# Moving the rotation tables of the state space stage from the attention stage to the second up projection, with their stores on GpSimd's own queue

### Which function is being tuned?

```python
def s5_mixer(h, w_in, log_dt, lam_re, lam_im, b_re, b_im, c_re, c_im, d_skip, w_glu, w_out):
    u = (h @ w_in).astype(f32)
    dt = jnp.exp(log_dt.astype(f32))[:, None]
    mag = jnp.exp(lam_re * dt)
    a_re = mag * jnp.cos(lam_im * dt)
    a_im = mag * jnp.sin(lam_im * dt)
    ...
    # per group of 16 channels: 64 complex states, x[t] = a * x[t-1] + bb u[t]
    # y[t] = c_re x_re[t] - c_im x_im[t]
    ...
    y = jax.nn.gelu(y + d_skip * u)
    y = y * jax.nn.sigmoid(y @ w_glu)
    return y @ w_out

def swiglu(h, w_gate, w_up, w_down):
    return (jax.nn.silu(h @ w_gate) * (h @ w_up)) @ w_down

def second_block(x, ...):
    for i in range(2):
        h = rmsnorm(x, mix_pre_gain[i])
        m = fox_mixer(h, ...) if i % 2 == 0 else s5_mixer(h, ...)
        x = x + rmsnorm(m, mix_post_gain[i])
        h = rmsnorm(x, ffn_pre_gain[i])
        x = x + rmsnorm(swiglu(h, ffn_w_gate[i], ffn_w_up[i], ffn_w_down[i]), ffn_post_gain[i])
    return x
```

### Which lines change?

The 16 calls of `turn_tables` go from between `s5_parameters` and `weight_sums` into `weight_sums`: one behind every second of its 32 transfers, which belong to the second up projection. Each table is stored by GpSimd's own DMA queue, right behind its last sum, and no longer by SyncE's queue; the semaphore that told SyncE of a finished table goes, and so do SyncE's waits for it. GpSimd still waits, ahead of table k, until the stores of all earlier ones have landed; SyncE still waits for all 16 ahead of the loads of s5.

```diff
-        turn_new_done = sem("turn_new_done")
...
-            def turn_store(n):
-                if n % 2 == 0:
-                    k = n // 2
-                    sp.wait_ge(turn_new_done, k + 1)
-                    sp.dma_start(turn_dram[k // 2][:, :, 2 * (k % 2):2 * (k % 2) + 2, :], turn_new[:, :, :, :])\
-                      .then_inc(turn_out, 16)
-
             for j in range(KT):
                 for t, part in enumerate((0, 1, 3)):
                     load_fm(S_QKG + 3 * j + t, dram["fox_in"][4 * j + part])
-                    turn_store(3 * j + t)
             for idx in range(KT):
                 load_pairs(S_FO, idx, dram["fox_out"])
-                turn_store(3 * KT + idx)
...
                     own.add(pool.tensor_tensor(t1, re[:, :, src], m_im, ALU.mult))
                     tt(t2, im[:, :, src], m_re, ALU.mult)
                     tt(im[:, :, dst], t1, t2, ALU.add)
-                pool.sem_inc(turn_new_done, 1)
+                pool.dma_start(turn_dram[k // 2][:, :, 2 * (k % 2):2 * (k % 2) + 2, :], turn_new[:, :, :, :])\
+                    .then_inc(turn_out, 16)
...
             s5_parameters()
-            for k in range(PAIRS // 2):
-                turn_tables(k)
+
             def weight_sums(start):
...
                     else:
                         pool.dma_start(v_dram[to, m], src[m], max_dma_last_dim=4 * FH * P).then_inc(v_step, 16)
+                    if t % 2:
+                        turn_tables(t // 2)
             weight_sums(S_UP2 + 2)
```

### What does the profiler show before the change?

How to read it: one execution, slowest core, us unless ns; L and a number is a source line. 1 busy time by engine, 2 the same in 40 slices (tenths; PEclk the granted TensorE clock), 3 DMA queues, 4 the chain that set the end, 5 groups by cost and what they waited for, 6 DMA issues and landing times.

```text
span 1699.4 us, 21739 instructions
## 1 busy us (share of the span) xinstructions
PE 1636.5 (96%) x8385; PEld 1355.5 (80%) x8385; DVE 1019.0 (60%) x1645; ACT 679.4 (40%) x1078; POOL 267.5 (16%) x777
## 2 busy tenths in 40 slices
PE   6489999999999999999999999999999999999997
PEld 5478888888877787778888888888878888888886
DVE  6988666686554776756333337667727633333576
ACT  4455433323344767754222222333225522222564
POOL 2011700000017777730110100000010000000000
PEclk8789999999999999999999999999999999999999
DMA  8923233334342222225787763467853223232564
GB/s 351 384 76 100 87 100 99 98 126 138 98 120 84 69 76 65 85 81 169 212 197 210 211 163 126 137 191 229 261 157 125 92 98 99 100 99 88 167 190 144
DMA packets 150521, 242.30 MB, mean 143 GB/s; under 512 B 29601, under 2 KB 112913, under 8 KB 147090
## 3 DMA queue, kind: packets, MB, share of 16 engines
q1 hardware_dynamic: 130898, 210.49, 38.8%
q0 software_dynamic: 4608, 23.07, 6.0%
q10 hardware_dynamic: 14912, 7.34, 1.6%
HBM read 223.05 MB, written 40.89 MB: 155 GB/s over the span
## 4 chain that ended last, share of the span: by engine, by line
PE 86%; DVE 6%; DMA 4%; ACT 2%; issue 1%; POOL 0%; ACTq 0%; DVEq 0%; SPq 0%
PE bank L2014 26%; PE bank L2015 26%; PE bank L2016 26%; DVE ada L1338 2%; DMA u_scratch<-us 1%; PE bank L2328 1%; PE bank L2301 1%; PE bank L2146 1%; DVE htok L1322 1%; PE bank L2457 1%; DMA raw<-in_fox_in 1%; PE bank L2054 1%; DVE w_lo L1235 1%; ACT junk_h L874 1%; DVE xt L1298 1%
## 5 line engine op out<-in xcount | busy, mean ns | idle before, releaser
L2014 PE MATMUL bank<-hh,w_hi 128*128 128x512 f32 (+1 forms) x1440 | 552.7, 384 | 5.2 <-POOL hl L2009 3.3
L2015 PE MATMUL bank<-hl,w_hi 128*128 128x512 f32 (+1 forms) x1440 | 549.2, 381 | 0.0
L2016 PE MATMUL bank<-hh,w_lo 128*128 128x512 f32 (+1 forms) x1440 | 548.9, 381 | 0.0
L806 ACT ACTIVATE w_hi<-raw 128x1024 fp32r<-128x1024 f32 (+1 forms) x282 | 293.7, 1046 | 360.5 <-DMA raw<-in_dn 115.2
L1235 DVE TENSOR_TENSOR w_lo<-raw,w_hi 128x1024 fp32r<-128x1024 f32 (+1 forms) x282 | 335.6, 1209 | 170.2 <-ACT w_hi L806 165.9
L2014 PEld LDWEIGHTS bank<-hh,w_hi 128*128 128x128 f32 x1440 | 272.3, 189 | 58.8 <-POOL hl L2009 3.7
L2016 PEld LDWEIGHTS bank<-hh,w_lo 128*128 128x128 f32 x1440 | 272.4, 189 | 51.8
L2015 PEld LDWEIGHTS bank<-hl,w_hi 128*128 128x128 f32 x1440 | 272.6, 189 | 50.6
L2014 PE MATMUL bank<-w_hi,hid 128*128 128x512 f32 x352 | 138.2, 392 | 0.0
L2016 PE MATMUL bank<-w_hi,hid 128*128 128x512 f32 x352 | 137.1, 389 | 0.0
L2015 PE MATMUL bank<-w_lo,hid 128*128 128x512 f32 x352 | 137.0, 389 | 0.0
(11 more groups left out here) (324 smaller groups left out, 2184.3 us busy)
## 6 DMA issues: line engine op xcount, KB each, us to landing
raw<-in_up SPq DMA_DIRECT2D x132, 512.0 KB, 3.3
raw<-in_dn SPq DMA_DIRECT2D x55, 512.0 KB, 4.2
ada<-in_ada_w SPq DMA_DIRECT2D x24, 1024.0 KB, 8.6
v_scratch<-in_dn POOLq DMA_DIRECT2D x24, 704.0 KB, 6.4
raw<-in_fox_in SPq DMA_DIRECT2D x32, 512.0 KB, 3.7
raw<-in_s_w SPq DMA_DIRECT2D x24, 512.0 KB, 3.8
raw<-v_scratch SPq DMA_DIRECT2D x20, 512.0 KB, 3.8
v_scratch<-v_scratch POOLq DMA_DIRECT2D x8, 704.0 KB, 5.1
```

The source lines that it names most:

```text
L806: act.activation(w_hi[:, n % RING, 0:w], raw[:, n % RING, 0:w], ACT.Copy).then_inc(hi_done, 1)
L2014: pe.matmul(dst, w_h, r_h, start=first, stop=False, skip_group_check=True)
L2015: pe.matmul(dst, w_h, r_l, start=False, stop=False, skip_group_check=True)
L2016: return pe.matmul(dst, w_l, r_h, start=False, stop=last, skip_group_check=True)
```

### How fast was the old version?

| | before |
|---|---|
| median of 3 runs | 1698.54 us (1698.29 to 1701.11) |
| the profiled execution's own time | 1701.21 us |
| its span in the trace | 1699.4 us |
| TensorE busy (matmul) | 1636.5 us, 96% |
| VectorE busy | 1019.0 us, 60% |
| ScalarE busy | 679.4 us, 40% |
| GpSimd busy | 267.5 us, 16% |
| TensorE in the chain that ended last | 86% |
| mean granted clock | 0.984 |

### What did the forecast say?

TensorE was taken to bound the kernel in attention and the second up projection. From 1698.5 us, less 1 for shorter VectorE waits, plus 2 for SyncE's wait, it forecast about 1700 us, range 1696 to 1712.

### What happened to the run time?

The kernel now needs 2.3% more time.

The changed kernel took 1738.62 us (median, 1734.88 to 1740.68) against 1699.01 us of the kernel before: a ratio of 1.0229, with a 95% interval of 1.0208 to 1.0249, so about 39 us slower (38.9 us by the ratio, 39.6 us between the medians). Its profiled execution took 1734.88 us, the shortest of its times, while that of the kernel before took 1701.21 us, more than any of the others, so that the two traces lie only 33.6 us apart (spans of 1733.0 and 1699.4 us).

What follows compares the result with a forecast made beforehand.

Steps and rivals of the forecast that it cites:

- Attention gives nothing back when the tables leave it: In attention TensorE is busy 40.0 of 40 us, so taking out the tables and SyncE's 16 stores removes work it doesn't await.
- the credit of 1 us: In attention, about 1 us gained from shorter waits on VectorE once the tables and SyncE's stores leave.
- The cost can only come from SyncE's wait for the last table, ahead of the s5 loads: At the start of s5, SyncE holds back loads until the last table lands: nothing to a few us, taken as 2 us.
- The chain on GpSimd ends at 1133 us: Sums and tables from 793.9 us: ten pairs in the up projection, six in the down projection, then 2 us of landing.
- The quiet case of 11.9 us: On GpSimd, the last table's time before the change, used for tables in the up projection; 14.5 us beside a busy VectorE.
- SyncE may come as late as 1136 us at no cost: Ahead of s5, weights go at 1145.0 us and the loads before them take about 9 us to issue.
- 1 us more a pair: On GpSimd's chain, queued sums or slowed tables: 16 us more, release about 1149 us, weights 13 us late, 1712 us total.
- 3 us of slack: Ahead of s5, the forecast chain end of 1133 us lies 3 us inside the latest free release of 1136 us.

### Why was the prediction wrong?

The prediction said 1700 us, within 1696 to 1712 us, most likely no change that matters. The kernel took 1738.62 us against 1699.01. The main cause is that SyncE, which waits for the last of the 16 table stores before it may load the weights of s5 (the hold, below), was released at 1165.2 us, 32 us later than the 1133 us of the forecast, since the chain of sums and tables on GpSimd took longer: TensorE stood idle for 32.0 us. The steps of the prediction in turn:

- **Attention gives nothing back when the tables leave it: right in its reading, the credit of 1 us not seen.** TensorE was busy for 40.0 of 40 us there with GpSimd at work and without. With the tables left ahead of the sums and stored by GpSimd's own queue, the last went out at 492.5 us, ahead of the stretch of attention (499 to 743 us) in which they had been stored, and the kernel took 1.0004 times that of before (0.9992 to 1.0016). An effect of 1 us could hide in that interval.
- **The cost can only come from SyncE's wait for the last table, ahead of the s5 loads: the main cause, and the one that I named.** SyncE waited 37.3 us for the last store, ScalarE 35.6 us for the first s5 weights behind it, and TensorE 32.0 us. With the same tables made and stored in the same places a second time, to a spare region, and the real ones made early, so that the load was the same and the wait was met at once, the kernel took 1.0045 times that of before, not 1.0229. So the hold is about 31 of 39 us, by subtraction.
- **The chain on GpSimd ends at 1133 us: wrong by 32 us, and this is the step that failed.** Two sums and a table were to take 20.1 us in the up projection (its terms, 11.9 for the table, 6.5 for the gap between two sums and twice 0.8 for issues, add up to 20.0) and 22.6 in the down projection, where the table was put at 14.5. The first ten pairs took (1009.28 - 791.41)/10 = 21.8 us, and the six from there to the last store (1162.69 - 1009.28)/6 = 25.6 us. Ten times 1.7 and six times 3.0 us are 35 us; the chain began 2.5 us earlier than before, and so 32 us are left. The quiet case of 11.9 us was the last table of the kernel before. In the changed kernel the first ten took 13.6 us on average, with VectorE busy for 32 to 49% of their time, and the last six 22.6, 17.9, 17.8, 18.1, 14.7 and 10.5 us, 16.9 on average and not 14.5. The rest is the gap of two sums, 7.0 us on average in the first ten pairs and 7.6 in the others, not 6.5.
- **SyncE may come as late as 1136 us at no cost: right for the issue of the weights, incomplete for their landing.** Only 6.1 us between SyncE's last load for the tables of s5 and the weights were free, and of 35.5 us of later release 29.2 reached the issue of the weights, as the slack would have it. Then it took 8.8 us from their issue to ScalarE in place of 3.5, right behind a burst of 14 transfers issued in the 9 us ahead of them. The slack was counted, and not that the free 6 us had also let the burst drain. With one and with two of the tables made ahead of the sums the burst also stood right ahead of the weights, and they took 8.7 and 8.2 us; with the stores alone moved to GpSimd's queue (6.3 us free) and with SyncE's wait moved behind the first four s5 weights (4.6 us free) they took 3.4.
- **The range.** I wrote that 1 us more a pair would end at 1712 us, and made that the edge of the range. The pairs missed by 1.7 and 3.0 us. A chain of 16 links multiplies the error of each, and 3 us of slack at the end of 340 us was no ground for calling the cost small: the mechanism stood in the forecast, its size did not.
- **What the forecast left out: the load itself.** About 8 us stay with the hold taken away. In that run the s5 weights, issued at 1147.41 us, reached ScalarE 7.0 us later in place of 3.5, and TensorE waited 3.0 us on the transposes' input and 2.6 us until VectorE had read a result out of its bank. That the transfers of the sums, which ended by about 1003 us before the change, are the reason is likely but only argued; they weren't taken out alone. Two things speak for it. The kernel with a table behind each of the first 16 sums, whose sums last until 1197 us, lost 1.03% with no wait for tables. And in that kernel and in the one with the tables made twice a sum was under way when the first s5 weights were issued, and they reached ScalarE 6.4 and 7.0 us later; where no sum was under way and the burst was not right ahead (before the change, with the stores alone moved, with the wait moved down) it was 3.5, 3.4 and 3.4 us. The free time behind the burst was also a little shorter in the first two, 3.9 and 3.1 us against 4.6 and more, so that the two causes aren't parted.

Two more runs show that the time goes by the moment of release and not in proportion to the number of tables. With one table of the 16 made ahead the release came 19.5 us earlier and the span was 17.5 us shorter; with two ahead the release was 2.5 us later than with one (1148.15 against 1145.67 us) and TensorE's idle time was 2.5 us longer (13.3 against 10.8 us), at the same ratio of 1.0113. With the wait moved behind the first four s5 weights the kernel still lost 0.99%, since the fifth stood behind it: ScalarE waited 18.2 us for that one, and TensorE 14.6 us for the load that ScalarE issues next.

### What carries over to other kernels?

A wait in the program of a queue that issues in order delays all that stands behind it (here by up to 37.3 us): before work is moved later, list what is behind the wait that it ends in, and work out the time of release from the sum of the whole chain at its slowest rows, with the error times the number of links. A gap of GpSimd between transfers is not free room for its arithmetic when a chain of waits runs through it, since the chain grows by each thing put in. And work that an engine with time to spare does early need not be moved: here, taking the tables out of attention brought nothing that could be measured.

### What did the runs show of the hardware?

GpSimd's small operations took here about the length of the VectorE operation beside them. GpSimd's timeline in the changed kernel, and below it VectorE's:

```profile
1021.45 0.21 POOL L1841 TENSOR_TENSOR turn_new<-turn_t 128x4 f32<-128x4 f32 x1
...
1022.16 0.21 POOL L1841 TENSOR_TENSOR turn_new<-turn_t 128x4 f32<-128x4 f32 x1
...
1022.93 0.64 POOL L1841 TENSOR_TENSOR turn_t<-turn_new 128x8 f32<-128x8 f32 x1
1023.65 0.65 POOL L1841 TENSOR_TENSOR turn_new<-turn_t 128x8 f32<-128x8 f32 x1
...
1026.44 1.19 POOL L1918 TENSOR_TENSOR turn_t<-turn_new 128x16 f32<-128x16 f32 x1
1027.59 1.19 POOL L1841 TENSOR_TENSOR turn_t<-turn_new 128x16 f32<-128x16 f32 x1
...
1022.83 0.68 DVE L1524 TENSOR_TENSOR prod_b<-z_im,b_raw 128x512 f32<-128x512 f32 x1
1023.55 0.69 DVE L1229 TENSOR_TENSOR bt<-bt,prod_b 128x512 f32<-128x512 f32 x1
...
1026.33 2.38 DVE L1225 TENSOR_TENSOR w_lo<-raw,w_hi 128x1024 fp32r<-128x1024 f32 x2
```

0.21 us while VectorE stands still (it starts again at 1022.19), 0.65 beside operations of 0.69, and 1.19 beside two that take 2.38 together. Their own size isn't the reason: the last product of a table, 128x62, took 0.32 us at the end of the last table of the kernel before. VectorE doesn't pay: the same operations took 0.68 and 0.69 us, and the two 2.36 us, in the kernel before, where GpSimd was idle at that time. This is why a table of tiny operations takes more beside a busy VectorE, and why its cost can't be carried from stage to stage: in the changed kernel it took 10.5 us with VectorE idle, 12.9 with it busy for 33% of the time, and 22.6 with 82%. It isn't in proportion, as another took 17.8 us at 80%. The Trainium skill, in "SBUF — State Buffer", section "SBUF: two separate sides", says that a VectorE operation with both inputs in SBUF and a GpSimd operation that reads SBUF take turns on one pair of ports, each for its whole length, and doesn't let them share; these rows agree as to GpSimd's waiting. By the same section VectorE would wait too where GpSimd started first; of that this trace shows next to nothing, as the VectorE operation that began at 1022.19 us, while GpSimd's of 1022.16 us ran, took 0.72 us, and 0.69 us in the kernel before.

The granted clock fell during the idle time: 1.00 from 1150 to 1155 us, 0.57 from 1155 to 1160, then 0.50, that is 1.2 of 2.4 GHz, also from 1185 to 1190 us, in which TensorE started again (at 1185.46), then 0.67 from 1190 to 1195 and 1.00 after that. It cost little here: from the first s5 weights at ScalarE, 34.6 us late (1183.09 against 1148.50), to the first result of s5 sent to DRAM, 35.5 us late (1197.69 against 1162.16), only 0.9 us were added.
